# Five slots and eight rows instead of six and six in the two rings of an expert layer

### What is the reference?

```python
def peer_ffn(h, wq, k1, k2, u_tab, v_tab):        # u_tab, v_tab: (16384, 1024)
    ...
        v1, i1 = lax.top_k(s1, PEER_TOPK)
        v2, i2 = lax.top_k(s2, PEER_TOPK)
        ...
        eid = jnp.take_along_axis(cand_id, top_pos, axis=-1)
        g = jax.nn.softmax(top_s, axis=-1)
        ue = u_tab[eid]
        ve = v_tab[eid]
        act = jax.nn.gelu(jnp.einsum('pd,phkd->phk', xb, ue))
        return jnp.einsum('phk,phkd->pd', g.astype(xb.dtype) * act, ve)
```

### Which lines change?

One slot of the ring for the tables is given up for two more buffers in the ring of fetched rows. The memory in use is the same, and no line of the program's text beside these two changes; the waits `n - SLOTS + 1` and `n - ROWS + 1` follow the constants, and GpSimd's wait for the first keys and its memset of the mask, at `n == 16 + ROWS`, come two fetches later.

```diff
-SLOTS = 6
+SLOTS = 5
 SLOT = 2 * D
-ROWS = 6
+ROWS = 8
```

### What does the profiler show before the change?

How to read it: one execution, slowest core, us unless ns; L and a number is a source line. 1 busy time by engine, 2 the same in 40 slices (tenths; PEclk the granted TensorE clock), 3 DMA queues, 4 the chain that set the end, 5 groups by cost and what they waited for, 6 DMA issues and landing times. The chain is left out here.

```text
span 2561.1 us, 28992 instructions
## 1 busy us (share of the span) xinstructions
PE 2194.0 (86%) x11288; PEld 1511.9 (59%) x11288; DVE 1223.0 (48%) x2510; ACT 492.7 (19%) x1132; POOL 522.1 (20%) x523
## 2 busy tenths in 40 slices
PE   1955989888899999978898999999997997468987
PEld 1734868677753334746776777633334865357765
DVE  4555477788654441131278788444422203541033
ACT  1030021266500000131111466200001002210022
POOL 3211102455343320000012555233300000000000
PEclk9978989999999999988999999999997998669989
DMA  7846568799899993313368999799973420033310
GB/s 280 326 151 226 208 234 321 281 391 389 310 405 424 423 407 144 132 66 134 121 229 308 364 391 401 294 423 424 423 306 115 148 84 1 1 132 128 135 66 17
DMA packets 165545, 625.14 MB, mean 244 GB/s; under 512 B 16816, under 2 KB 26704, under 8 KB 132512
## 3 DMA queue, kind: packets, MB, share of 16 engines
q1 hardware_dynamic: 94880, 369.17, 37.2%
q0 software_dynamic: 69120, 251.69, 25.3%
q10 hardware_dynamic: 1408, 2.43, 0.3%
HBM read 621.35 MB, written 1.05 MB: 243 GB/s over the span
## 5 line engine op out<-in xcount | busy, mean ns | idle before, releaser
L350 PE MATMUL bank<-h_fm,big 128*128 128x256 f32 x2208 | 500.2, 390 | 70.8 <-PEq L90 70.8
L350 PEld LDWEIGHTS bank<-h_fm,big 128*128 128x128 f32 x2208 | 432.5, 196 | 137.8 <-issue 76.0
L895 PE MATMUL bank<-big,h_fm 128*128 128x256 f32 x2048 | 467.2, 383 | 0.0
L956 PE MATMUL bank<-big 128*128 128x512 f32 x1024 | 456.3, 598 | 0.0
L895 PEld LDWEIGHTS bank<-big,h_fm 128*128 128x128 f32 x2048 | 385.7, 193 | 50.0 <-issue 0.8
L855 POOL DMA_INDIRECT big<-in_peer_u,fetch x192 | 231.4, 1205 | 653.6 <-DMA fetch<-fourth 398.0
L956 PEld LDWEIGHTS bank<-big 128*128 128x128 f32 x1024 | 189.4, 190 | 266.4 <-issue 266.3
L855 POOL DMA_INDIRECT big<-in_peer_v,fetch x192 | 209.1, 1089 | 356.5 <-DVE big L1128 112.7
L1116 DVE SCALAR_TENSOR_TENSOR big<-big,h_tok 128x1024 f32<-128x1024 f32 x128 | 152.9, 1224 | 39.0 <-DMA big<-in_peer_u,fetch 32.1
L399 DVE COPY big<-bank 128x512 f32<-128x512 f32 (+2 forms) x38 | 25.0, 657 | 288.6 <-PE bank L350 201.1
L261 PE MATMUL bank<-big,ones 128*128 128x256 f32 x192 | 62.7, 498 | 100.9 <-ACT big L246 100.9
(11 more groups left out here) (284 smaller groups left out, 2061.0 us busy)
## 6 DMA issues: line engine op xcount, KB each, us to landing
big<-in_peer_ut SPq DMA_DIRECT2D x128, 1024.0 KB, 7.0
big<-in_peer_v SPq DMA_DIRECT2D x128, 1024.0 KB, 7.8
big<-in_ada_t POOLq DMA_DIRECT2D x96, 512.0 KB, 5.7
big<-in_w_in SPq DMA_DIRECT2D x10, 2048.0 KB, 10.7
big<-in_even_w_in SPq DMA_DIRECT2D x10, 2048.0 KB, 7.8
big<-in_peer_wq SPq DMA_DIRECT2D x8, 2048.0 KB, 10.1
big<-in_odd_w_in SPq DMA_DIRECT2D x8, 2048.0 KB, 8.2
big<-in_w_out SPq DMA_DIRECT2D x4, 2048.0 KB, 10.1
```

The lines of the kernel that those rows point to most:

```text
L350: last = nc.tensor.matmul(m.ps[i % 8][:, h * T:(h + 1) * T], w[:, k, f:f + P], act_in[:, k, :], start=(k == 0), stop=(k == kchunks - 1))
L895: end = nc.tensor.matmul(out, m.h_fm[:, c, P:T], u_slots[(GROUPS * r + g) % SLOTS][:, c, :], start=(c == 0), stop=(c == C - 1), skip_group ...
L956: end = nc.tensor.matmul(m.ps[6 + x][:], w[:, key, 0:P], v_slots[(U_LOADS + n) % SLOTS][:, j, x * BANK:(x + 1) * BANK], start=(key == 0), ...
```

### What were the times without the change?

| what | value |
|---|---|
| median of 3 runs | 2559.53 us |
| profiled execution, its own time | 2562.83 us |
| its span in the profile | 2561.1 us |
| TensorE (PE) busy | 2194.0 us, 86% |
| VectorE (DVE) busy | 1223.0 us, 48% |
| GpSimd (POOL) busy | 522.1 us, 20% |
| DMA queue q1 (the tables' slots, weights) | 369.17 MB, 37.2% |
| DMA queue q0 (the fetched rows) | 251.69 MB, 25.3% |
| landing of in_peer_v slots, median | 7.8 us |

### Faster or slower?

Run time went up by 0.78%.

| | before | after |
|---|---|---|
| median | 2559.01 us (2557.49 to 2559.82, 4 runs) | 2578.25 us (2567.42 to 2582.74, 4 runs) |
| ratio | | 1.0078, 95% interval 1.0043 to 1.0112 |
| profiled execution, its own time | 2562.83 us | 2567.42 us |
| its span | 2561.1 us | 2565.7 us |

A forecast was written before the change was run, and what follows sets the result against it. It took TensorE to bound the summing of the values and the DMA to be saturated in rounds 8 to 14. Waits of 12 to 13 us a layer, less 5 us for both, gave about 20 us net; predicted 2575 us, range 2552 to 2600.

The forecast's parts named there:

- The sum in the forecast: Whole kernel: 12 to 13 us of waits a layer, less 5 us for both layers, about 20 us net slower.
- Main cause, as forecast: Rounds of the u table: few_logits' fourth slot is issued one group of 16 matmuls later, losing 3.65 us.
- the step that failed: Waits for u-table loads: some 0.5 us in each of three rounds, 1.5 to 2 in five, about 3 in the last two.
- a term too high and two too low: u-table waits by round: last two about 3 us; first three some 0.5 us each, five with fetches 1.5 to 2.
- The values: Summing of values: second load of a pair, issued about 12 us before use, still fits; nothing expected.
- What the rows give back: Rounds 8 to 14, DMA saturated: 1 MB more fetched beforehand is worth 2.5 us; 5 us off for both layers.
- the strongest way to the other side: Extra rows take away most of TensorE's 14.3 us a layer waiting for VectorE, loads land in time: 2540 us.

### Why the prediction came out right

The forecast was 2575 us (2552 to 2600), slower with a chance of 0.62; 2578.25 us was measured, 1.0078 of before with an interval of 1.0043 to 1.0112. The sum in the forecast had in fact come to 20 us, that is 2580 us, and was shaded to 2575; the measurement lies between the two.

**Main cause, as forecast.** An expert layer takes the u table in 16 rounds of four slots of 1 MB, and each round opens with `few_logits`, 64 matmuls that need all four slots at once. With five slots the load of a round's fourth slot is issued after the third group of logits of the round before instead of after the second, one group (3.65 us) later, and TensorE waits for it ahead of `few_logits`. TensorE's waits for that table went from 16.8 to 42.7 us. Shown by two runs: the slot taken away alone, with the rows left at six, gave 2581.15 us, and six slots with only the loads for rounds 1 to 8 issued one group later gave 2580.99 us, beside 2559.18 us for the kernel before. The forecast had 12 to 13 us of waits a layer, 25 us for both; 25.9 us more were measured.

**Where the waits lie: the step that failed.** The forecast had 0.5 us in each of the first three rounds, 1.5 to 2 us evenly in the five with fetches, and about 3 us in the last two. These terms make 12 to 14.5 us a layer if the 3 us are for the last two rounds together, and 15 to 17.5 us if they are for each; only the first reading reaches the 12 to 13 us that it went on with. Measured in the first layer, ahead of `few_logits`: 1.0, 0 and 1.0 us in rounds 1 to 3, then 5.3, 2.8, 0, 2.8 and 1.0 us in rounds 4 to 8, and none in rounds 9 to 15; in the second layer 1.0, 0 and 1.1 us, then 4.8, 3.8, 0, 3.0 and 0.8 us, and none. Less what the kernel before had at the same places, the five rounds with fetches gave 10.5 and 11.1 us, more than the 7.5 to 10 us forecast, the first three 1.9 and 2.0 us for 1.5 us, and the last two nothing for 3 us. The largest wait is the one behind the start of the fetches, which go out back to back in round 3: from the end of the third group (about 409.0 us) to the start of `few_logits` (418.2 us) pass 9.2 us, where 6.8 us pass one round later. It is as large with six rows (5.4 us). The last two rounds cost nothing: round 15 lasts 18.6 us in every trace. That the total of the waits came out is luck: a term too high and two too low met.

**Two things that the sum left out, of opposite sign.** Some of the waits are followed by matmuls at the lower clock: in round 5 `few_logits` took 5.35 us for 3.66 us, with a mean granted clock of 0.74 (partly 1.2, partly 2.4 GHz) where it had been 1.00, and over the kernel its matmuls went from 130.1 to 136.3 us. By the Trainium skill ("TensorE: Matmul & The Clock Gate", Part 1, on the HAM clock gate) the clock of the array has these two levels and follows how busy TensorE has just been; the trace agrees in this round, 1.00 without the wait and 0.74 around it. But behind a wait of the same 2.75 us, with the slot alone taken away, the clock stayed at 1.00 and `few_logits` took 3.66 us. Against it, a wait that was there before took up part of the loss: ahead of the transposes of round 5 TensorE waits for ScalarE, 8.3 and 8.6 us in the two layers before and 4.5 us in each after, and 21.3 against 13.4 us over the kernel. With the two, rounds 0 to 7 grew by 11.3 us in the first layer (12.4 us more of waiting for the table and 2.7 us more of busy time, less 3.8 us of waiting for ScalarE) and by 12.1 us in the second (13.2 and 3.1 us, less 4.1 us).

**The values.** The forecast had nothing from them, as the second load of a pair still has some 12 us. With only the v table's loads issued later the kernel took 2557.61 us, ratio 0.9991 (0.997 to 1.0012), with no wait of TensorE for that table. The landing of a row fetch in this stretch rose from 14.8 to 20.4 us with eight rows, and TensorE stayed busy all 60 us of the part from 760 to 820 us.

**What the rows give back: near in size, elsewhere than forecast.** The forecast took 5 us for it, from 1 MB fetched beforehand at a saturated DMA. The changed kernel, run again beside the one with the slot alone, was 6.5 us faster (2574.62 for 2581.15 us), though their runs overlap. The traces are clearer. TensorE's waits where it places the routing weights, rounds 8 to 14, are 32.2 us over the kernel in all three traces with eight rows and 37.4 to 40.0 us in all five with six; and round 8 takes 26.9 to 27.9 us with eight rows (29.0 and 29.8 us where the memset is in pieces and a later slot slows it) and 29.7 to 32.4 us with six. So most of the gain lies in round 8 and not all along the saturated stretch. Before, GpSimd's memset of the mask, just ahead of round 8, holds up the fetches for 8.64 us, and VectorE, out of rows, waits 6.5 us at that point; with eight rows it does not. That the memset is the cause is read from the traces; it was not isolated, since cutting the memset in four pieces left 5.3 us of the wait and the time as it was (ratio 1.0006).

**Why not more: the strongest way to the other side.** The forecast named 2540 us if the rows took away the 14.3 us a layer that TensorE waits for VectorE. That is the first layer's part from 520 to 700 us; both layers together had 23.9 us of it. The rows took away all but 2.7 us, and it brought little: "issue" at the same place, read as a wait of 2.69 us a round for ScalarE's half of the same operands, rose from 16.1 to 29.5 us, and the two together fell by 7.8 us. That shift between the two is not the rows' doing alone, as with six slots and six rows and only the v table's loads later they were 9.2 and 29.5 us. With VectorE's waits for u rows down to 6.3 us in the whole kernel (five slots, eight rows, the memset in pieces), rounds 9 to 14 still took 164.6 to 167.4 us, against 165.4 and 166.3 us before.

### What carries over to other kernels?

When a consumer takes its ring in bites (here four slots at once), the spare is the ring's depth less the bite: going from six slots to five halves it, from two to one. Compare the time from the issue that the last piece of a bite waits for to its use with the landing time of that stage, and do it for each stage, as a round with more work between has room that a lean one lacks. Before giving a queue more depth to take away a wait, see what the waiting engine waits for next; here a wait of 2.7 us for another engine stood behind it.

### What did the runs show of the hardware?

- The wait's length is not always its whole price: behind 2.75 us of waiting the next 64 matmuls took 1.69 us longer in the changed kernel (5.35 for 3.66 us, mean granted clock 0.74), and no longer behind 2.75 us at the same place with the slot alone taken away (3.66 us, clock 1.00). Of the 16 waits of 2.4 to 3.3 us for the u table in the five traces that have them, nine were followed by such slower matmuls and seven were not.
- The run times go with the mean granted clock of the run: 2567.42 us at 0.931, 2578.4 and 2578.1 us at 0.926, 2582.74 us at 0.925 and 2586.98 us at 0.919, all of the changed kernel. Which of the two follows from the other is not shown.
- A 1 MB load lands in 4.7 to 4.8 us where no rows are fetched. The Trainium skill ("DMA: Bandwidth & Descriptors", Anatomy of one DMA) has about 2.0 us fixed plus the bytes at 436 GB/s, fitted for transfers that GpSimd issues; the estimate from it is 4.4 us, and the measurement is 0.3 to 0.4 us above it. Where rows are fetched too, 6.8 to 9.2 us pass from the end of the group that frees the slot to the matmul that waits for the load (rounds 3 and 4 of the first layer).
- Eight fetches in flight instead of six raised the landing of one in the values from 14.8 to 20.4 us, at the same DMA share of 1.02 and 423 to 424 GB/s: a deeper queue there adds only latency. The slot has no part in it, as with five slots and six rows it was 14.8 us too. Before, and after:

```profile
big<-in_peer_v,fetch POOLq DMA_INDIRECT x90, 14.8
...
big<-in_peer_v,fetch POOLq DMA_INDIRECT x86, 20.4
```
